# Groups of four dense matmuls between the steps of attention

## What was changed

The running total of parts given out by each step of a segment is rounded down to a multiple of four; the last step of the segment takes what remains. The jobs, their order and the steps stay the same; a step gets 0, 4 or sometimes 8 parts where it got one to three, and where a job's last part moves to another step, so does the place at which the other engines look for it.

```diff
@@ def _plan_jobs(segs):
         steps = segs.get(seg, [])
         total = sum(_parts(kind) for kind, _, _ in by_seg[seg])
-        given = [(total * (i + 1)) // len(steps) for i in range(len(steps))]
+        given = [(total * (i + 1)) // len(steps) // 4 * 4 for i in range(len(steps))]
+        if steps:
+            given[-1] = total
         if seg >= 0:
             quota += [g1 - g0 for g0, g1 in zip([0] + given, given)]
```

## The computation

```python
for l in range(DEPTH):                      # DEPTH = 1; x is (8, 2048, 1024) float32
    h = rmsnorm(x, norm_w[l])
    proj = h @ w_in[l]                      # 1024 -> 9776 columns
    (h_a, b_a, c_a, z_a, q, k_c, v_c, k_s, v_s, k_w, v_w,
     g_nsa, z_b, g_mix) = jnp.split(proj, offsets, axis=-1)
    y_a = short_conv_mixer(h_a, b_a, c_a, z_a, conv_w[l], conv_b[l]) @ w_proj_a[l]
    o_b = nsa_attention(q, k_c, v_c, k_s, v_s, k_w, v_w, sigmoid(g_nsa), ...)
        # 16 heads of 64, 4 key/value groups; three branches, each a causal softmax with ALiBi:
        # compressed blocks, the 8 best blocks of 64 keys, a window of 512 keys
    y_b = (o_b * jax.nn.silu(z_b)) @ w_proj_b[l]
    g = jax.nn.sigmoid(g_mix).reshape(B, T, N_MIXERS, D_MODEL)
    mixed = g[:, :, 0] * y_a + g[:, :, 1] * y_b
    x = x + mixed @ w_out[l]
return rmsnorm(x, final_norm_w)
```

## Where the time went without the edit

| | |
|---|---|
| median of 3 runs | 1219.45 us (1219.24 to 1325.89) |
| the profiled execution | 1214.32 us, span 1213.3 us |
| PE (TensorE) busy | 1106.0 us, 91% of the span |
| ACT (ScalarE) busy | 746.5 us, 62% |
| DVE (VectorE) busy | 555.0 us, 46% |
| POOL (GpSimd) busy | 320.8 us, 26% |
| exponential (L727) | 864 instructions, mean 579 ns |
| value matmuls (L566) | 3296, 128x65 |
| convolution's dense matmuls (L464) | 969 recorded, 128x512 |
| share of PE in the chain that ended last | 75% |

### Profiler output for the unedited kernel

One profiled execution on the slowest core, in us unless ns is written; L12 is line 12 of the kernel. 1 busy time (PEld: TensorE's weight loads), 2 busy tenths in 40 slices (PEclk: granted clock), 3 DMA queues, 4 the chain that ended last, 5 costly groups with the idle time before them and its releaser, 6 DMA issues.

```text
span 1213.3 us, 28263 instructions; the slowest of 8 cores (1209.6 to 1213.3 us)
## 1 busy us (share of the span) xinstructions
PE 1106.0 (91%) x9695; PEld 647.5 (53%) x9864; DVE 555.0 (46%) x1196; ACT 746.5 (62%) x1336; POOL 320.8 (26%) x349
## 2 busy tenths in 40 slices
PE   2698999999899999999899998989999899999995
PEld 1346665665665665566556554655554344444442
DVE  3533644544455454455453546555442233433344
ACT  4753677888776888777788865778771113333432
POOL 4211143151360612174414046260407000000000
PEclk9899999999999999999999999999999999999997
DMA  9985500006220300460040009221019941241224
GB/s 235 185 85 54 58 8 20 14 14 61 38 33 25 41 20 6 50 74 9 20 49 12 11 19 135 37 34 30 10 60 203 187 99 35 70 131 43 70 70 156
DMA packets 117782, 76.18 MB, mean 63 GB/s; under 512 B 63117, under 2 KB 110989, under 8 KB 117645
## 3 DMA queue, kind: packets, MB, share of 16 engines
q0 software_dynamic: 88656, 27.42, 23.4%
q1 hardware_dynamic: 28989, 46.95, 13.0%
HBM read 84.98 MB, written 16.78 MB: 84 GB/s over the span
## 4 chain that ended last, share of the span: by engine, by line
PE 75%; issue 7%; ACT 6%; DVE 5%; DMA 4%; POOL 2%; SPq 1%; DVEq 0%; ACTq 0%; POOLq 0%
PE psb L464 17%; PE psb L629 14%; PE psb L540 12%; PE psb L566 7%; PE psb L417 7%; PE psb L438 5%; PE psb L603 4%; DMA s_wt<-wpb 3%; PE psb L426 2%; PE psb L543 2%; PE psb L530 1%; ACT s_Pb L727 1%; ACT s_Q L672 1%; DMA s_xt<-x 1%; PE psb L560 1%
## 5 line engine op out<-in xcount | busy, mean ns | idle before, releaser
L727 ACT ACTIVATE s_Pb<-psb 128x512 bf16<-128x512 f32 (+1 forms) x864 | 489.8, 579 | 176.6 <-PE psb L543 104.2
L464 PE MATMUL psb<-s_hT,s_wc 128*128 128x512 bf16 x969 | 296.4, 380 | 19.4 <-ACT s_Q L672 4.6
L566 PEld LDWEIGHTS psb<-s_V,s_Pb 128*128 128x128 bf16 x3296 | 209.5, 98 | 147.9 <-issue 5.2
L566 PE MATMUL psb<-s_V,s_Pb 128*128 128x65 bf16 x3296 | 241.4, 193 | 11.2 <-ACT s_Pb L727 3.3
L540 PE MATMUL psb<-s_Q,s_KS 128*128 128x512 bf16 (+3 forms) x584 | 194.2, 344 | 0.0
L1036 POOL TENSOR_TENSOR s_prod<-s_O_st,s_coef 128x768 f32<-128x768 f32 x64 | 96.3, 1504 | 343.4 <-DVE s_coef L901 343.4
L417 PE MATMUL psb<-s_hT,s_wa 128*128 128x512 bf16 x480 | 138.5, 393 | 20.3 <-ACT s_hT L657 15.3
L464 PEld LDWEIGHTS psb<-s_hT,s_wc 128*128 128x128 bf16 x1024 | 92.1, 98 | 72.3 <-issue 26.4
L629 PE MATMUL psb<-s_hT,s_wt 128*128 128x512 bf16 x499 | 121.1, 383 | 5.0 <-DVE s_O_st L890 2.2
L890 DVE COPY s_O_st<-psb 128x260 f32<-128x260 f32 x128 | 54.6, 427 | 150.1 <-PE psb L566 149.9
L540 PE MATMUL psb<-s_Q,s_KW 96*128 96x512 bf16 x448 | 118.8, 302 | 2.5 <-DVE s_V L798 2.5
(11 more groups left out here) (124 smaller groups left out, 1482.8 us busy)
## 6 DMA issues: line engine op xcount, KB each, us to landing
s_xt<-x SPq DMA_DIRECT2D x16, 512.0 KB, 17.9
s_wc<-w_in POOLq DMA_DIRECT2D x32, 256.0 KB, 7.1
s_xr<-x SPq DMA_DIRECT2D x16, 512.0 KB, 5.3
out<-s_os SPq DMA_DIRECT2D x16, 512.0 KB, 3.8
s_wa<-w_in POOLq DMA_DIRECT2D x10, 512.0 KB, 6.4
scr_a<-s_oas SPq DMA_DIRECT2D x32, 128.0 KB, 1.8
scr_b<-s_obs SPq DMA_DIRECT2D x16, 256.0 KB, 2.1
s_wt<-w_in POOLq DMA_DIRECT2D x8, 512.0 KB, 21.5
```

The costliest lines, as they stand in the source:

```text
L464: mm = tensor.matmul(bank[:, :], wc[s][:, k, :], hT[:, k, tcols(j.b)], start=(k == 0), stop=(k == 7))
L566: mm = tensor.matmul(acc[:, i * 65:(i + 1) * 65], P[:, at:at + 128], V2s[s.g % 2][:, p.kt, vb, :], start=(s.first and p.off == 0 and i == ...
L727: scalar.activation(P[:, 0:s.width], bank[:, 0:s.width], AF.Exp).then_inc(s_exp, 1)
```

## Timing with the edit

Change in run time: -1.5%.

The kernel after takes 1199.62 us (median), the kernel before 1219.35 us in the same comparison: ratio 0.9846, 95% interval 0.9834 to 0.9858.

What follows compares the result with a forecast made beforehand. TensorE was taken to bound attention, with some 42 us of idle time to win or enlarge. From 1219 us, 6 off for shorter bank waits and 2 added for exponentials gave about 1215 us, 8 times in 10 between 1203 and 1230 us.

Steps and rivals of the forecast that it cites:

- Direction and mechanism: Attention: groups of four fall two steps later, giving VectorE and ScalarE 0.34 to 0.65 us more to read a bank.
- the size of that term: TensorE's waits for bank read-out in attention, such as for s_sz: twenty waits at 0.3 us shorten, 6 us off.
- Fewer changes of work save nothing: Inside an attention step on TensorE: no gap where the kind of work changes, so fewer changes save nothing by themselves.
- Exponentials in pairs: ScalarE in attention: the odd exponential has about 1.5 us until its value matmuls, instead of 2.0 us; 2 us added.
- The way to a slower end: Stretches with busy ScalarE: a bank copy ahead of a pair delays value matmuls 0.1 us in some 250 pairs; 1242 us.
- The idle time of 5.7 us in 100: TensorE's average idle time in two attention stretches; over about 740 us, some 42 us to win or enlarge.

## Afterwards

### Why the prediction was wrong

The change made the kernel 1.5% faster, 1199.62 against 1219.35 us; forecast were 1215 us, and 1203 to 1230 us as the range. That it would stay within 2%, to which 0.87 was given, came true. The main cause is that a dense job now starts later while it ends in the same step, so that the two banks of the dense jobs have more time to be read out: TensorE's waits before dense matmuls fell from 38.1 to 14.4 us. That it is the start and not the grouping was shown by two kernels that each grouped half of every job: with the first four parts held together, which starts every job as late as the change does, the kernel took 1199.03 us; with the last four, which leaves the starts where they were, 1217.28 us, beside 1217.76 us for the kernel before. A third bank for dense jobs, taken from the value sums, with the old order, took 1200.56 us.

- **Direction and mechanism: right.** The prediction said that a group of four dense matmuls falls later and so gives the other engines 0.34 to 0.65 us more to read a bank (the two steps by which it let the group fall later are 0.68 us). By the plan the reuse of a bank comes on average 5.84 steps after its job's end, not 4.33; 1.51 steps of 0.34 us, the length of a step without dense work, are 0.51 us.
- **The step that failed: the size of that term.** What the later start saves was put at twenty waits of 0.3 us, 6 us in all; it was 23.7 us. The starts in the trace show 48 waits before dense matmuls in the kernel before; 23.7 us / 48 = 0.49 us won on the average one, about the whole slack. Both factors were too small. They were taken from the profile's listing of waits, which goes by pairs of lines, so that many short entries have to be added up: on a core with all records it holds 35 waits of dense matmuls with 28 us in all. And it leaves out waits up to 0.15 us and counts a matmul as busy to its modelled end. One wait is listed with 1.72 us, before a dense matmul that starts at 790.64 us. The matmul ahead of it, of 128 columns, starts at 788.71 us and is recorded with 0.22 us, but where such a matmul is followed at once the next one starts 0.06 us later; by starts the wait is 1.87 us. The Trainium skill ("Perfetto Trace Analysis", section "Tensor Engine Instruction (MATMUL, LD_WEIGHTS)") says that the end of a matmul in a profile is a model and not a measurement; no run here shows the true end, and the 0.15 us are the distance from the modelled end to the time at which a next matmul could have started.
- **Fewer changes of work save nothing: right, as far as the runs show.** All gaps under 0.15 us together fell from 45.7 to 41.7 us with the change, which has 458 fewer steps with dense work. But they fell as far, to 41.5 us, with the first four parts of each job held together, where 244 fewer steps have dense work, and rose to 47.0 us with the last four held together, where it is 214 fewer. These 4 us go with the later start and not with the number of changes; what they are made of stays open.
- **Exponentials in pairs: right in direction, too small.** Two us were added for value matmuls that wait longer, because a step without dense work is shorter than an exponential; it was 7.8 us (6.9 to 14.7 us), a third of what the later start won. What the listing holds of such waits is mostly for exponentials: 1.3 us before, 4.9 us after. Another 2.5 us went to longer waits before scores, for which the sum had no term.
- **The way to a slower end did not come.** It had ScalarE fall behind on pairs of exponentials, with 0.1 us more for value matmuls in some 250 pairs, to 1242 us. Value matmuls waited 34 times for over 0.15 us where it was 18, and lost 7.8 us and not 25.
- **Two readings of the working were off.** The idle time of 5.7 us in 100 came from a core that lacks 169 of 9864 matmul records; on one with all of them it is 4.5 us, and attention lasted 789 and not 740 us. Neither is in the sum. And 250 times 0.1 us on top of 1215 us are 1240 us, not 1242 us.

### What to carry to other kernels

Where work fills a small ring of banks, look at when the next user of a bank starts and not only at when the last one ends: holding the first parts of a job back cost TensorE little here, since it had other work for that time (7.8 us more before value matmuls against 23.7 us won before dense ones). The kernel came out as fast as with a third bank taken from the value sums, which won 37.3 us before dense matmuls and lost 18.3 us before value matmuls. Align groups with the jobs: groups of four cut across jobs took 1236.68 us, those that end with the job 1199.62 us. Before sizing waits, add up the gaps between starts over the whole stretch; the Trainium skill ("Perfetto Trace Analysis", section "Matmuls") advises to rotate matmul groups through banks so that read-out overlaps the next group. The traces here agree, with 0.8 us of waits before dense matmuls at three banks in rotation, but show that two still left 38.1 us.

### What was not expected of the hardware

Back-to-back activations on ScalarE overlap in the record: one exponential of 128x512 alone is recorded with 0.60 us (the first line, of the kernel before), two in a row with 1.08 us and three with 1.57 us (the second line, of the kernel after), so each further one costs about 0.48 us.

```profile
552.69 0.60 ACT L727 ACTIVATE s_Pb<-psb 128x512 bf16<-128x512 f32 x1 [0.30 <-PE psb L543]
...
775.43 1.57 ACT L729 ACTIVATE s_Pb<-psb 128x512 bf16<-128x512 f32 x3 [0.88 <-PE psb L547]
```

It accounts for ScalarE's lower busy time after the change: the recorded times of its 1336 instructions add up to 784.9 us before and 784.1 us after, but 38.7 us of them overlap before and 69.6 us after. The lower busy time did not make the kernel faster: with the last four parts of each job held together it was 723.0 us, where 746.5 us stood before, and the kernel took the same time.
